# First block's product-key stages beside half a recurrence: all rows of v weighted and summed on TensorE

### What does this kernel compute?

```python
def block(args):
    xb, eb, gb = args                      # 128 tokens, their 128 experts, their 128 gates
    ub = jnp.take(u, eb, axis=0)
    hb = jax.nn.gelu(jnp.einsum('tkd,td->tk', ub, xb), approximate=False)
    vb = jnp.take(v, eb, axis=0)
    return jnp.einsum('tk,tkd->td', gb * hb, vb)
```

### What was edited?

In the two first-block stages, which run beside three units of the recurrence, TensorE takes every row of `v` instead of every second one; VectorE takes none. The other stages keep their shares (every third row beside six units, every second one alone). The matmul that starts a sum is now the first row of those that TensorE takes, and where VectorE has summed nothing, its last step copies the PSUM banks instead of adding them.

```diff
 class Shares:
     def __init__(self, every):
         self.every = every
         rows = range(ROWS)
+        self.first = 1 % every
...
     def on_tensor(self, m):
         _, table, n = row_of(m)
-        return table == 1 and n % self.every == 1
+        return table == 1 and n % self.every == 1 % self.every
...
-    shares = Shares(2 if beside is None or len(beside.units) < len(UNITS) else 3)
+    shares = Shares(2 if beside is None else 1 if len(beside.units) < len(UNITS) else 3)
...
                     t, _, n = row_of(m)
-                    if n == 1:
+                    if n == shares.first:
                         pe.wait_ge(sums_out, t) if t else pe.wait_ge(scores_out, 5)
...
                         ins = pe.matmul(c.ps[SUM_BANKS[half]][:], diag[:, k % DIAGS, :],
-                                        ring[:, m % slots_n, half * HALF_D:(half + 1) * HALF_D], start=(n == 1), stop=(n == LAST))
+                                        ring[:, m % slots_n, half * HALF_D:(half + 1) * HALF_D], start=(n == shares.first), stop=(n == LAST))
...
                 def finish(t):
-                    dve.wait_ge(used, before[t])
+                    if t in before:
+                        dve.wait_ge(used, before[t])
...
-                        ins = dve.tensor_tensor(acc[:, t, cols], acc[:, t, cols], c.ps[SUM_BANKS[half]][:], ALU.add)
+                        if t in before:
+                            ins = dve.tensor_tensor(acc[:, t, cols], acc[:, t, cols], c.ps[SUM_BANKS[half]][:], ALU.add)
+                        else:
+                            ins = dve.tensor_copy(acc[:, t, cols], c.ps[SUM_BANKS[half]][:])
```

### What did one profiled run look like?

One profiled execution on the slowest core, in us unless ns is written; L12 is line 12 of the kernel. 1 busy time (PEld: TensorE's weight loads), 2 busy tenths in 40 slices (PEclk: granted clock), 3 DMA queues, 4 the chain that ended last, 5 costly groups with the idle time before them and its releaser, 6 DMA issues. The chain is left out here.

```text
span 6361.5 us, 65838 instructions
## 1 busy us (share of the span) xinstructions
PE 3966.6 (62%) x23805; PEld 2161.7 (34%) x23805; DVE 3869.1 (61%) x7485; ACT 761.7 (12%) x1715; POOL 3000.6 (47%) x2578
## 2 busy tenths in 40 slices
PE   6476457776746577766637777773555676545555
PEld 3425423332444233334524444441111134321111
DVE  1711678765274787653488787649776314388765
ACT  0100111110111111110111111101000001110001
POOL 0200267777022677770056566517777400067776
PEclk9588767778858677778766667686767885676678
DMA  3243589889225898893378788849999740279998
GB/s 102 55 172 105 192 289 335 315 314 345 86 55 190 301 332 311 311 348 116 127 276 291 276 278 295 282 162 330 356 354 382 296 148 14 103 279 363 359 363 335
DMA packets 497404, 1581.60 MB, mean 249 GB/s; under 512 B 51428, under 2 KB 106824, under 8 KB 492744
## 3 DMA queue, kind: packets, MB, share of 16 engines
q0 software_dynamic: 368640, 1342.34, 58.2%
q1 hardware_dynamic: 128464, 235.33, 11.2%
HBM read 1569.52 MB, written 7.96 MB: 248 GB/s over the span
## 5 line engine op out<-in xcount | busy, mean ns | idle before, releaser
L683 PE MATMUL bank<-ring,diag 128*128 128x512 f32 x2392 | 1723.8, 863 | 994.6 <-DMA ring<-in_l_pv,idx_u 552.7
L950 POOL DMA_INDIRECT ring<-in_l_pu,idx_u x768 | 867.1, 1129 | 1335.8 <-DVE idx_u L826 993.2
L683 PEld LDWEIGHTS bank<-ring,diag 128*128 128x128 f32 x2392 | 570.1, 262 | 1895.2 <-issue 1775.5
L831 DVE CUSTOM_DVE_ANT_0 ring<-ring,Hf 128x1024 f32<-128x1024 f32 x768 | 935.9, 1219 | 262.7 <-DMA ring<-in_l_pu,idx_u 240.3
L950 POOL DMA_INDIRECT ring<-in_l_pv,idx_u x768 | 877.1, 1142 | 395.4 <-issue 220.2
L950 POOL DMA_INDIRECT ring<-in_peer_u,idx_u x512 | 587.9, 1148 | 843.3 <-DVE idx_u L826 603.4
L870 DVE SCALAR_TENSOR_TENSOR acc<-ring,weight,acc 128x1024 f32<-128x1024 f32 x672 | 860.5, 1280 | 187.0 <-DMA ring<-in_l_pv,idx_u 69.1
L950 POOL DMA_INDIRECT ring<-in_peer_v,idx_u x512 | 597.9, 1168 | 293.7 <-issue 131.4
L831 DVE CUSTOM_DVE_ANT_0 ring<-ring,Hp 128x1024 f32<-128x1024 f32 x512 | 622.2, 1218 | 124.6 <-DMA ring<-in_peer_u,idx_u 118.3
L741 ACT ACTIVATE diag<-c_ident,weight 128x128 f32<-128x128 f32 x598 | 236.6, 401 | 2654.0 <-PE bank L683 1949.9
L1263 POOL TENSOR_TENSOR KV<-KV,GQ 128x2048 f32<-128x2048 f32 x14 | 70.5, 5051 | 467.1 <-DMA KV<-v_scratch 466.7
(11 more groups left out here) (434 smaller groups left out, 5478.3 us busy)
## 6 DMA issues: line engine op xcount, KB each, us to landing
wb<-in_l_mod_w SPq DMA_DIRECT2D x24, 2048.0 KB, 7.9
ring<-in_l_pq SPq DMA_DIRECT2D x10, 2048.0 KB, 12.6
KV<-v_scratch SPq DMA_DIRECT2D x64, 256.0 KB, 13.2
w_in_first<-in_w_in SPq DMA_DIRECT2D x8, 1544.0 KB, 6.6
wb<-in_w_in SPq DMA_DIRECT2D x8, 1544.0 KB, 6.5
pre_first<-in_l_w_in SPq DMA_DIRECT2D x8, 1536.0 KB, 10.1
kept_inputs<-pair_rows SPq DMA_DIRECT2D x12, 1024.0 KB
ring<-in_l_pu,idx_u POOLq DMA_INDIRECT x768
```

The source lines that it names most:

```text
L683: ins = pe.matmul(c.ps[SUM_BANKS[half]][:], diag[:, k % DIAGS, :], ring[:, m % slots_n, half * HALF_D:(half + 1) * HALF_D], start=(n == 1) ...
L831: dve.tensor_tensor_reduce(out=ring[:, m % slots_n, :], in0=ring[:, m % slots_n, :], in1=H[:, t, :], scale=1.0, scalar=0.0, op0=ALU.mult, ...
L950: pool.indirect_dma_start(out=ring[:, m % slots_n, :], out_offset=None, in_=(u, v)[table], in_offset=bass.IndirectOffsetOnAxis(ap=idx_u[:, ...
```

### How long did it take before?

| what | before |
|---|---|
| time, median of 3 runs | 6359.41 us (6335.43 to 6375.54) |
| the profiled execution's own time | 6363.23 us |
| span of its profile | 6361.5 us |
| PE (TensorE matmul) busy | 3966.6 us, 62% |
| DVE (VectorE) busy | 3869.1 us, 61% |
| ACT (ScalarE) busy | 761.7 us, 12% |
| POOL (GpSimd) busy | 3000.6 us, 47% |
| TensorE clock granted, mean | 0.73 of full |
| gathers of the first block's `u` (L950, in_peer_u) | 512, from 725.9 to 2803.2 us |

### What did the forecast say?

TensorE was to become the bound: 640 + 170 + 65 = 875 us a stage against 690, so 185 us growth, 370 us for two stages, with nothing returned by VectorE. Forecast 6730 us, range 6600 to 6900 us.

### What happened to the run time?

Run time went up by 1.3%.

| | before | after |
|---|---|---|
| median | 6346.26 us (6328.86 to 6375.54, 10 runs) | 6429.55 us (6414.66 to 6459.98, 10 runs) |
| ratio to before, 95% interval | | 1.0132 (1.011 to 1.0154) |
| the profiled execution's own time, its span | 6363.23 us, 6361.5 us | 6435.87 us, 6434.1 us |
| mean granted TensorE clock | 0.73 | 0.77 |

The account below looks back on a forecast made before the run.

Parts of the forecast that it names:

- the sign: Whole kernel: slower, with a chance of 0.90 for slower by over 1%, 0.06 for within 1%, 0.04 for faster.
- VectorE's 164 us a stage return nothing: Two touched stages: VectorE loses 128 instructions of 1.28 us each, 164 us, which come off the path and gain no time.
- TensorE's matmul time and not the hand-over through ScalarE: Two touched stages: TensorE gets 361 us more work a stage and becomes the bound; ScalarE's doubled diagonals are hidden.
- The stretch: One stage, from the first row of v near 900 us to the last near 1590 us: 690 us before the change.
- The clock and a row's time: TensorE in a stage: 2.82 us a row, 256 rows 723 us at clock 0.735, taken as 640 us at 0.83.
- The sum over the whole stage: One stage: rows 640, other TensorE work 170, issue gaps 65, together 875 us against 690, so 185 us growth.
- the 65 us of issue gaps: TensorE in one stage: gaps between the recurrence's small matmuls took 57 us in 600, so 65 us in 690.
- The rival that the prediction named: Clock 1.0, gaps filled: 672 us, 18 less per stage, about 6325 us in all; within 1% had 0.06.

### Why the prediction had the sign and not the size

The forecast was 6730 us, with a range of 6600 to 6900 us; the median went from 6346.26 to 6429.55 us.

**The main cause.** Each row of v moved to TensorE costs it four matmul records, 1.72 us back to back at the full clock, where VectorE needed 1.28 us. TensorE has idle time for them nearly everywhere in the two stages, except in two places, and there the loss of 83 us (ratio 1.0132, 1.011 to 1.0154) arises. First, in the levels of the recurrence's units, where groups of small 32x32 matmuls each wait for the group before, TensorE was full before (36.1 us busy and 12.4 us of issue gaps in one window of 50 us), and with the added rows the gathers fell from some 294 to some 225 GB/s in these windows: 36.6 us over both stages, by the traces. Second, at the end of each stage, where only rows of v come, each takes TensorE 1.72 us and a gather had taken 1.42 to 1.46 us, so TensorE finishes alone: 24.1 us over both. Every second row of v given back to VectorE in just these places (47 of 256 a stage, so that 81 of the 128 moved rows stayed on TensorE) brought the kernel to 1.0009 (0.9993 to 1.0026) of the time before. With 27 rows given back in the levels alone it was 1.0053 (1.003 to 1.0075), and with 27 given back between the levels 1.015 (1.0108 to 1.0192).

**That VectorE's 164 us a stage return nothing: right to within some half a percent.** With VectorE's rows cut to one column and TensorE's load left as it was, the kernel took 1.0008 (0.9985 to 1.0031) of the time before. With TensorE's new load and VectorE's old rows kept beside it, it took 1.0173 (1.0142 to 1.0203), against 1.0132 for the change. So TensorE's load makes the loss, and whether VectorE's relief gives 0.4% of it back is open.

**That TensorE's matmul time and not the hand-over through ScalarE costs: right.** With all rows on TensorE but half of their columns, twice the diagonals were made for the matmul records of before, and the kernel took 0.9954 (0.993 to 0.9978) of the time before.

**The stretch: wrong.** The prediction put TensorE's rows of v between 900 and 1590 us, 690 us. The trace of the kernel before has the first of them at 815 us and the last at 1593 us, 778 us. The step of the prediction that fixed the stretch read a window of the busy table as the start and missed 88 us of a stage in which rows could be worked off.

**The clock and a row's time: mis-sized.** For the 256 rows the sum took 723 us at the old clock of 0.735, and 640 us at the 0.83 that it expected. The stretch was granted 0.91, against 0.75 before, and 987 of the 1024 records took 513 us, so all of them some 532 us. The term was 108 us too large. It came from raising the old mean in proportion to the clock; the records went from 0.68 to 0.52 us of busy time each. Only half of the error is the clock: at 0.91 the same step gives 723 x 0.735 / 0.91 = 584 us, still 52 us too many. Nor would the right clock have saved the forecast, as the whole sum at 0.91 comes to some 6590 us. (The prediction's range was said to reach a clock of 0.92, where its own sum gives 6571 us and not 6600.)

TensorE's clock has two levels, 1.2 and 2.4 GHz, and the mean tells how long each was held. In the first stage after, it was 0.98 and 1.00 in windows full of rows and 0.76 to 0.80 in the windows of the levels, where some rows between two groups of small matmuls took 3.8 us and others 2.0. The Trainium skill, in "TensorE: Matmul & The Clock Gate", Part 1, says of this clock that the default state is throttled and activity releases it; the trace agrees with this in the direction, 0.75 to 0.91 with 148 us more of work.

**The sum over the whole stage: the step that failed.** The prediction added TensorE's terms over the stage, 640 + 170 + 65 = 875 us, and took what exceeds 690 us as the growth, 185 us; the first stage grew by 35. With the measured terms, 532 us of rows, 156 us of other matmuls and the 65 us of issue gaps (64 in the trace after), the sum is 753 us, less than the 780 us that the stretch had before. It would have foretold no change. So the sign came out of two wrong terms, and that part of it was luck; what was right is that TensorE's load costs more than VectorE's relief gives. A sum over the stage lets the rows of one phase use the idle time of another, and a ring of 10 slots allows that only for 10 rows. Of the 127 us outside TensorE's busy time after, 43 us were waits for a row of v to land, none of them in the windows of the levels; the levels, full already, can't use them. The rival that the prediction named, a clock near full with the gaps filled and 6325 us, made the same error: it let the stage's mean decide.

The busy share also hid that TensorE was full. In the window from 1125 to 1175 us it was busy for 38.2 of 50 us and waited 11.7 us for its own issue, for nothing else. The Trainium skill, in "Perfetto Trace Analysis", section "Identifying the Most-Contended Engine", warns that matmul busy time is a poor measure of TensorE's nearness to its limit and gives two others instead, the share of the peak rate reached and the busy share of weight loads. Here the warning holds, and the second substitute does not help (the first was not worked out): weight loads were busy for 19.7 us in that window, 39%, and for 22.0 us, 44%, at the end of the stage where matmuls filled all 50 us.

### What carries over to other kernels?

When work moves to another engine in a pipeline with a shallow ring, cut the stage into windows of its phases and ask in each whether the receiver has room, counting its issue gaps as taken; a stage's mean says neither where it is full nor how much. Give such an engine its share by phase: here every row between the levels could move at no cost, and only those beside the small dependent matmuls and those after the last other work could not. Look at the end of a stage by itself: an engine that is slower per item than the transfer (here 1.72 us against 1.42 to 1.46) keeps its backlog until the transfers are over.

### What did the runs show of the hardware?

A row's four f32 matmul records of 128x512 took 1.72 us when rows followed one another at the full clock, where each record is 0.59 us long but starts 0.43 us after the one before. A single row between small matmuls was 1.98 us from its first start to its last end at the full clock, and 3.78 us at the lower one. Neither the length nor the mean duration of the records gives the price of rows that follow one another, since the records overlap; the distance of their starts does. The mean clock of the stretch rose from 0.75 to 0.91 when TensorE's busy share went from 69% to 84%, and the busy time of a record fell from 0.68 to 0.52 us: twice the rows took 1.5 times the time. With the columns halved, and so the records of before, the clock of the whole execution was 0.71, against 0.73 before and 0.77 after. And a group of 64 matmul records of 32x32 that is itself 1.9 us busy held TensorE for 3.6 us: 47 came within 0.73 us, then bursts of five or six that start 0.72 to 0.76 us apart, with gaps of 0.4 to 0.5 us:

```profile
925.99 3.78 PE L684 MATMUL bank<-ring,diag 128*128 128x512 f32 x4
...
938.79 0.73 PE L1777 MATMUL bank<-room 32*32 32x32 f32 x47
939.98 0.33 PE L1777 MATMUL bank<-room 32*32 32x32 f32 x5 [0.45 <-issue]
940.70 0.29 PE L1777 MATMUL bank<-room 32*32 32x32 f32 x6 [0.40 <-issue]
941.43 0.31 PE L1777 MATMUL bank<-room 32*32 32x32 f32 x5 [0.44 <-issue]
942.19 0.20 PE L1777 MATMUL bank<-room 32*32 32x32 f32 x1 [0.45 <-issue]
942.32 1.98 PE L684 MATMUL bank<-ring,diag 128*128 128x512 f32 x4
```

This is the timeline of TensorE in the kernel after: start and length in us, line, operation, how many, and in brackets the idle time before. What makes it pause after five or six of them was not tried.
